# First expert round of a routed layer: its rows by a one-hot product instead of a gather, and two experts' loads issued at other places

## Chip, core and metric

The kernel runs on one core of one Trainium2 chip. The metric is the device time of one execution in microseconds (us). TensorE (PE) multiplies matrices into PSUM, VectorE (DVE), ScalarE (ACT) and GpSimd (POOL) work element by element, and SyncE (SP) issues most transfers; 16 DMA engines carry them. All engines run at the same time and wait for one another through semaphores. The two levels of TensorE's clock are 1.2 and 2.4 GHz; the profile gives the granted clock as a share of the higher one.

## What is computed

One decoder layer for 512 prompt tokens and 8 sample tokens, 520 in all, width 1024: a mixing sub-layer, cross-attention into 256 memory tokens, and a mixture of experts. All is float32. Only the last part matters here:

```python
xt = rms_norm(x, norm_g)                              # 520 x 1024
g_idx = argmax(xt @ router_g + b)                     # 1 of 4 groups
top_v, top_i = top_k(e_logits of that group, 2)       # 2 of its 8 experts
top_w = softmax(top_v) * p_g
for g in range(4):                                    # 32 experts in all, each 1024 -> 256 -> 1024
    act = silu(xt @ exp_w1[g]) * (xt @ exp_w3[g]) * comb[:, g]
    out = out + act @ exp_w2[g]
y = rms_norm(x + out, final_g)
```

Each expert has 3 MiB of weights (w1, called the gate here, w3, the up half, and w2, the down half, 1 MiB each), 96 MiB for all 32.

## The kernel before

Up to about 382 us the two earlier sub-layers run. The last of it is the output projection `wo` of the attention, cut into units of one weight block and one half of the tokens; the end of each unit increments `mm_ready`. TensorE then turns the result from columns into rows: `t00` to `t41`, two halves for each of the five token tiles (four of 128, one of 8). ScalarE copies them out of PSUM as `x2`, which stays on chip, and stores the same rows in DRAM as `x_rows` (L1013 to L1020).

**Routing.** From the router's logits VectorE finds for every token its two experts (`who`, `both`, to L1547). Each expert has a place in the order of work and a block of rows ("slots"). TensorE and VectorE then hand small matrices to and fro: sums over tokens (`count`), the rank of each expert by its number of tokens (`rank`), the first slot and capacity by rank (`block`), overflow (`starts`), the expert at each place (`place`), and for every token its slot. From that VectorE builds one-hot matrices `row_hot` and `hot_no` (L1624 to L1629), and TensorE multiplies them (`listed`, L2187) into the list `ids` of the tokens in each slot. A second, longer list product, `slot_lists`, gives each slot its norm factor and weight (`of_slot`). VectorE then works out how many extra turns there are (L1662 to L1672) and raises `pass_ready`.

**Rounds.** Slots come in rounds of 128 rows. `ROUNDS` names 14: a round holds one, two or four experts; rounds 9 and 12 hold four. A loop adds two more rounds for each turn. The first seven places are fixed, so round 0 always holds experts 0 and 1, with 64 rows (`CAP`) each. For round q TensorE transposes the 128 gathered rows `xe` (`gathered_columns`, L2206), which ScalarE (left half) and VectorE (right half) copy with the norm's gain as `xeT`; multiplies by w1 (`gate_ready`), then by w3 (`hid_ready`) (`hidden`, L2214); transposes the next round's rows; transposes the gated activations (`act_columns`); and multiplies by w2 (`down`), after which `y_done` rises. VectorE adds the result to the row buffer and GpSimd scatters it to DRAM (`y_rows`). At the end, the two rows of each token are read back, added and normed.

**Getting the rows.** GpSimd gathers them from `x_rows` by an indirect transfer into one of four buffers `xe`. The gather for round q+2 is issued in round q. That of round 1 takes its indices from `gids`, made from `ids`. Round 0 has a short cut, since its experts are known: a sum over tokens gives each token's position among those of experts 0 and 1 (`first_pos`), VectorE makes the one-hot `first_hot` (L1560), TensorE multiplies it by the tokens' numbers (L2165), and VectorE makes the indices `first_gids` (L1573). The gather then starts once `x_rows` is stored. While they wait, TensorE runs filler matmuls on a matrix of ones (`kept_busy`): 2, 20, 6 and 4 calls.

**Weights.** Seven slots (`RING`) hold one expert each. SP's list orders the experts' transfers; each wait in it holds back all that follows. Experts 0, 1, 6 and 2 are loaded during `wo`, expert 3 after the last unit of `wo`, expert 4 after the rows are turned and stored (L690, L691), the gate and up halves of expert 5 after the first gather has landed (L694). From there on, the gate half of a coming expert waits for the gate matmuls of the round that frees its slot, the up half for its up matmuls, the down half for its down product. `load_down(5, 5)` waits for the slot lists, as its place in memory is that of `row_hot`. Place 7 and 8 follow round 0.

The lines that the prediction's steps touch: SP L686 to L714, ACT L1013 to L1045, DVE L1547 to L1672, PE L2155 to L2270, POOL L2380 to L2408.

Of the kernel before, what the change touches and what calls it, by code (L numbers as in the profile page):

```python
# [29 lines left out]
P = 128  # L30
# [42 lines left out]
ROUTE_BY_PE = {"first_pos": 1, "count": 2, "rank": 3, "block": 4, "starts": 5, "place": 6, "ids": 7, "of_slot": 8}  # L73
ROUTE_BY_DVE = {"first_hot": 2, "less": 3, "at_place": 4, "at_rank": 5, "over": 6}
# [3 lines left out]
NO_TOKEN = 1 << 10  # L78
# [97 lines left out]
def trunk_kernel(nc, a, outs):  # L176
# [6 lines left out]
    with ExitStack() as ctx:  # L183
# [87 lines left out]
        first_gids = sb("first_gids", [P, 1], I32)  # L271
        first_no = sb("first_no", [P, NT, 2], F32R)
        token_no = sb("token_no", [P, NT])
# [108 lines left out]
        first_hot = at("first_hot", [P, NT, 2, CAP], F32R, s_at + 2560)  # L382
# [107 lines left out]
        xe_landed = [sem(f"xe_landed{i}") for i in range(ROWS)]  # L490
        xt_done = sem("xt_done")
# [79 lines left out]
        def _(sp):  # L571
# [114 lines left out]
            load_down(1, 1)  # L686
            sp.wait_ge(mm_ready, len(MM_ORDER))
            load_gate_up(3, 3)
            load_down(3, 3)
            sp.wait_ge(ta_ready, len(TA_ORDER))  # L690
            sp.wait_ge(x_stored, 16 * NT)  # L691
            load_gate_up(4, 4)
            load_down(4, 4)
            sp.wait_ge(xe_landed[0], 16)  # L694
# [7 lines left out]
            for q, places in enumerate(ROUNDS):  # L702
                coming = [p + RING for p in places if p + RING < FIXED]
                if coming:
                    which = [expert_at(p) for p in coming]
                    for h, free in enumerate((gate_ready, hid_ready)):
# [55 lines left out]
        def _(act):  # L762
# [249 lines left out]
            for j, (t0, n) in enumerate(TILES):  # L1012
                if j == NT - 1:  # L1013
                    act.wait_ge(g_dif, 1)
                    act.activation(g_ex[:], g_ex[:], ACT.Exp).then_inc(g_exp, 1)
# [4 lines left out]
                act.dma_start(x_rows[t0:t0 + n, :], x2[0:n, j, :]).then_inc(x_stored, 16)  # L1020
            act.wait_ge(g_dif, 2)
# [52 lines left out]
        def _(dve):  # L1074
# [536 lines left out]
            link(dve.tensor_copy(slot_f[:], slot_i[:]))  # L1611

# [134 lines left out]
        def _(pe):  # L1747
# [466 lines left out]
            def hidden(q, j, loads, old=True, between=None):  # L2214
# [6 lines left out]
                for h, ready in enumerate((gate_ready, hid_ready)):  # L2221
# [8 lines left out]
                    if between and h == 0:  # L2230
                        between()
# [267 lines left out]
```

## Time and profile before

| | |
|---|---|
| time, median of 3 runs | 662.4 us (660.29 to 665.14) |
| time of the profiled execution | 664.04 us |
| its span | 662.2 us |
| PE busy | 600.6 us (91%), 4918 matmul records |
| DVE, ACT, POOL busy | 325.1, 186.5, 71.2 us |
| DMA | 179.46 MB, mean 271 GB/s |
| mean granted clock of TensorE | 0.964 |

The times of all rows are of the profiled execution, counted from the start of its span; its time is 1.8 us longer than the span. The busy share of TensorE counts fillers as work. Among the 40 slices of the page, the DMA engines are at 9 tenths or more from the 27th to the 37th.

### The profile page before, as it was taken

What the parts mean: (1) busy time and instruction counts of PE and PEld (TensorE: products, weight loads), DVE (VectorE), ACT (ScalarE), POOL (GpSimd) and SP (SyncE); (2) the same over time, 40 slices, a digit from 0 to 9 for tenths busy, and PEclk for the clock granted to TensorE, in tenths of its full rate; (3) what the DMA queues carried; (4) which work ended last, traced back from release to release, by engine and by line L of the source; (5) the groups of instructions that cost most, each with busy time, mean ns of one, the idle gap of its engine ahead of it and who ended that gap; (6) DMA issues with size and microseconds to landing.
All of it is one profiled execution on the core that took longest, in us unless ns stands there. A gap on an engine that the chain in (4) does not pass through costs nothing.

```text
span 662.2 us, 11996 instructions
## 1 busy us (share of the span) xinstructions
PE 600.6 (91%) x4918; PEld 478.8 (72%) x4918; DVE 325.1 (49%) x668; ACT 186.5 (28%) x319; POOL 71.2 (11%) x144
## 2 busy tenths in 40 slices
PE   9999999999999999998999999998998999588930
PEld 8999997677899999983778878554655656246610
DVE  5669799889644464676713165322212212111116
ACT  6423223345734344436003060111011011000203
POOL 1000000000002200000303111211111121102010
PEclk9999999999999999999999988999999999979975
DMA  8863210326554323769769588899999999999936
GB/s 324 308 263 94 98 65 2 131 86 219 162 171 157 118 74 129 255 238 381 272 249 409 235 320 333 355 411 418 417 420 419 421 418 420 420 420 420 386 123 279
DMA packets 35523, 179.46 MB, mean 271 GB/s; under 512 B 8967, under 2 KB 10407, under 8 KB 16645
## 3 DMA queue, kind: packets, MB, share of 16 engines
q1 hardware_dynamic: 26461, 163.46, 63.0%
q0 software_dynamic: 5600, 12.76, 5.1%
q10 hardware_dynamic: 3408, 2.48, 1.1%
q8 instruction: 39, 0.64, 0.4%
q14 instruction: 15, 0.12, 0.1%
HBM read 172.85 MB, written 15.61 MB: 285 GB/s over the span
## 4 chain that ended last, share of the span: by engine, by line
PE 73%; DMA 11%; issue 5%; SPq 5%; DVE 4%; ACT 2%; POOL 0%; DVEq 0%; ACTq 0%; POOLq 0%
PE ps L2227 13%; PE ps L1778 13%; PE ps L1780 12%; PE ps L1779 12%; PE ps L2256 7%; DMA w<-exp_w 4%; PE ps L1774 4%; PE ps L1892 3%; SPq L660 3%; DMA raw<-x_prompt 2%; DMA q_rows<-q_s 2%; DMA qb<-q_rows 2%; PE ps L1849 1%; PE ps L2058 1%; SPq L669 1%
## 5 line engine op out<-in xcount | busy, mean ns | idle before, releaser
L1778 PE MATMUL ps<-xH,w_h 128*128 128x260 f32 x480 | 138.4, 288 | 0.4 <-DVE xL L1416 0.3
L1780 PE MATMUL ps<-xL,w_h 128*128 128x260 f32 x480 | 135.6, 283 | 0.0
L1779 PE MATMUL ps<-xH,w_l 128*128 128x260 f32 x480 | 135.5, 282 | 0.0
L2227 PE MATMUL ps<-w,xeT 128*64 128x256 f32 (+2 forms) x1024 | 117.3, 392 | 9.1 <-DMA w<-exp_w 7.0
L2227 PEld LDWEIGHTS ps<-w,xeT 128*64 128x64 f32 (+2 forms) x1024 | 81.4, 140 | 48.6 <-issue 21.8
L1778 PEld LDWEIGHTS ps<-xH,w_h 128*128 128x128 f32 x480 | 90.3, 188 | 5.1 <-issue 4.3
L1779 PEld LDWEIGHTS ps<-xH,w_l 128*128 128x128 f32 x480 | 90.4, 188 | 0.3 <-issue 0.2
L1780 PEld LDWEIGHTS ps<-xL,w_h 128*128 128x128 f32 x480 | 90.4, 188 | 0.0
L1097 DVE TENSOR_TENSOR w_l<-raw,w_h 128x2048 fp32r<-128x2048 f32 x27 | 61.8, 2289 | 27.6 <-ACT w_h L780 27.5
L2256 PE MATMUL ps<-w,aT 128*64 128x512 f32 (+2 forms) x256 | 60.3, 628 | 16.0 <-DVE aT L1687 12.7
L780 ACT ACTIVATE w_h<-raw 128x2048 fp32r<-128x2048 f32 x27 | 51.6, 1910 | 21.4 <-PE ps L1780 19.5
L2256 PEld LDWEIGHTS ps<-w,aT 128*64 128x64 f32 (+2 forms) x256 | 19.3, 140 | 46.0 <-issue 32.6
L1680 DVE SCALAR_TENSOR_TENSOR gated<-ps,of_slot,silu 128x256 f32<-128x256 f32 x14 | 6.8, 484 | 93.3 <-PE ps L2227 93.3
L1694 DVE SCALAR_TENSOR_TENSOR xe<-ps,of_slot,xe 128x512 f32<-128x512 f32 x28 | 21.0, 751 | 46.3 <-PE ps L2256 46.3
L1030 ACT ACTIVATE xeT<-ps,gk 128x128 f32<-128x128 f32 x64 | 18.2, 367 | 88.2 <-PE ps L1774 88.2
L1780 PE MATMUL ps<-cL,w_h 128*128 128x260 f32 x128 | 36.2, 283 | 0.0
L1778 PE MATMUL ps<-cH,w_h 128*128 128x260 f32 x128 | 36.2, 283 | 0.0
L1779 PE MATMUL ps<-cH,w_l 128*128 128x260 f32 x128 | 36.0, 282 | 0.0
L1038 ACT ACTIVATE silu<-ps,of_slot 128x256 f32<-128x256 f32 x14 | 6.6, 473 | 101.4 <-PE ps L2227 85.5
L1402 DVE CUSTOM_DVE_ANT_0 ttr_out<-raw,qb 128x256 f32<-128x256 f32 x64 | 27.1, 424 | 8.5 <-DMA qb<-q_rows 6.7
L2391 POOL DMA_INDIRECT y_rows<-xe,ids x14 | 14.2, 1011 | 154.9 <-DVE xe L1694 154.9
L1191 DVE SCALAR_TENSOR_TENSOR cLf<-glu,cols,cLf 128x512 f32<-128x512 f32 x40 | 27.9, 744 | 0.1
(375 smaller groups left out, 865.6 us busy)
## 6 DMA issues: line engine op xcount, KB each, us to landing
w<-exp_w SPq DMA_DIRECT2D x96, 1024.0 KB, 23.2
raw<-weights SPq DMA_DIRECT2D x27, 1024.0 KB, 5.2
raw<-caches SPq DMA_DIRECT2D x16, 1024.0 KB, 6.0
qb<-q_rows POOLq DMA_DIRECT2D x4, 1024.0 KB, 7.5
yr<-y_rows SPq DMA_DIRECT2D x4, 1024.0 KB, 8.2
xT<-x_turned SPq DMA_DIRECT2D x4, 520.0 KB, 6.8
raw<-x_prompt SPq DMA_DIRECT2D x4, 512.0 KB, 11.8
x_rows<-x ACTq DMA_DIRECT2D x4, 512.0 KB
```

Of the source, the lines that this page charges most:

```text
L660: sp.dma_start(dst[:, h:h + 1, :], src[bass.ds(e, 1)].rearrange("o p f -> p o f")).then_inc(w13_in[h][s], 16)
L780: act.activation(w_h[n % 2][:], slot[:], ACT.Copy).then_inc(h_ready, 1)
L1097: dve.tensor_tensor(w_l[n % 2][:], slot[:], w_h[n % 2][:].bitcast(F32), ALU.subtract).then_inc(l_ready, 1)
L1191: ins = dve.scalar_tensor_tensor(conv[:, c, 0:SEQ], src, w, conv[:, c, 0:SEQ], ALU.mult, ALU.add)
L1402: last = dve.tensor_tensor_reduce(ttr_out[:], keys[:, (2 * s4 + t) * XH_DIM:(2 * s4 + t + 1) * XH_DIM], qb[h % 2][:, s, :], 1.0, 0.0, ALU. ...
L1694: dve.scalar_tensor_tensor(half, mm[1][:, b, :], weight, half, ALU.mult, ALU.add).then_inc(y_ready, 1)
L1774: return pe.transpose(out, src, ident[0:n, 0:n])
L1778: pe.matmul(out, h1, h2, start=start, stop=False)
L1779: pe.matmul(out, l1, h2, start=False, stop=False)
L1780: return pe.matmul(out, h1, l2, start=False, stop=stop)
L2227: last = pe.matmul((mm[0][half, j, 0:FF], ta[1][half, 0:FF])[h], xeT[j][:, k, half], w13[s][:, h, k, :], start=k == 0, stop=k == KT_D - 1)
L2256: last = pe.matmul(mm[1][half, b, :], aT[:, k, half], w2s[s][:, k, c], start=k == 0, stop=k == 1)
```

## The change

The gather of round 0 and what made its indices go. In their place:

- VectorE makes `first_not`, -1024 where a token goes to expert 0 or 1 and else 0. An identity matmul adds it to the positions, and VectorE, by adding 1024 and comparing with the slot number, makes a one-hot `first_hot` in two operations of [128, 5, 64], one for each expert.
- TensorE multiplies `first_hot` by the rows in `x2`, in two halves of 512 columns with five matmuls each, into the two `ta` banks (`rows_of_first`). The `rank` matmul stands between the two. ScalarE copies each half into `xe[0]`. TensorE transposes `xe[0]` into the same two banks, after the `place` matmul, and ScalarE alone copies all eight blocks as `xeT[0]`.
- `block` goes ahead of the position matmuls. The list product (`row_lists`) moves from ahead of round 0 to between its gate and its up matmuls, and the slot lists from there to behind the up matmuls. All fillers from `first` on go, 32 calls.
- SP orders: the gate half of place 3 (the fourth expert) right behind `wo`'s unit (5, 1), its rest and the gate half of place 4 (the fifth) behind the last unit, the rest of place 4 behind the turned rows, no longer behind their store. The gate and up halves of place 5 wait for both row products. The order of experts is copied out before the slot one-hots are made. `load_down(5, 5)` stands behind the up halves of places 7 and 8 and no longer behind their gate halves.
- ScalarE takes the exponential of the group logits after the last rows, not before the fifth tile's.

The diff, cut to its core (`NO_TOKEN` was 1024, and `NOT_HERE` is):

```diff
-ROUTE_BY_PE = {"first_pos": 1, "count": 2, "rank": 3, "block": 4, "starts": 5, "place": 6, "ids": 7, "of_slot": 8}
-ROUTE_BY_DVE = {"first_hot": 2, "less": 3, "at_place": 4, "at_rank": 5, "over": 6}
+ROUTE_BY_PE = {"count": 1, "rank": 2, "block": 3, "starts": 4, "place": 5, "ids": 6, "of_slot": 7}
+ROUTE_BY_DVE = {"first_not": 1, "first_hot": 2, "less": 3, "at_place": 4, "at_rank": 5, "over": 6}
...
             load_down(1, 1)
+            load_half(3, 3, 0)
             sp.wait_ge(mm_ready, len(MM_ORDER))
-            load_gate_up(3, 3)
+            load_half(3, 3, 1)
             load_down(3, 3)
+            load_half(4, 4, 0)
             sp.wait_ge(ta_ready, len(TA_ORDER))
+            load_half(4, 4, 1)
+            load_down(4, 4)
             sp.wait_ge(x_stored, 16 * NT)
-            load_gate_up(4, 4)
-            load_down(4, 4)
-            sp.wait_ge(xe_landed[0], 16)
+            sp.wait_ge(first_rows, 2)
             load_gate_up(5, 5)
...
-                        if q == 0 and h == 0:
+                        if q == 0 and h == 1:
...
-                if j == NT - 1:
-                    act.wait_ge(g_dif, 1)
-                    act.activation(g_ex[:], g_ex[:], ACT.Exp).then_inc(g_exp, 1)
                 for b in range(2):
                     src = take(f"t{j}{b}")
                     act.activation(x2[0:n, j, 512 * b:512 * b + 512], src[0:n, :], ACT.Copy).then_inc(ta_used, 1)
                 act.wait_ge(ta_used, TA_AT[f"t{j}1"] + 1)
                 act.dma_start(x_rows[t0:t0 + n, :], x2[0:n, j, :]).then_inc(x_stored, 16)
+            act.wait_ge(g_dif, 1)
+            act.activation(g_ex[:], g_ex[:], ACT.Exp).then_inc(g_exp, 1)
...
+            for b in range(2):
+                act.wait_ge(first_rows, b + 1)
+                act.activation(xe[0][:, 512 * b:512 * b + 512], ta[b], ACT.Copy).then_inc(ta_used, 1)
             act.wait_ge(r_in, 48)
-            columns_left(0, 0, False)
-            act.wait_ge(gids_ready, 3)
+            for k in range(KT_D):
+                act.wait_ge(*((first_rows, 3), (xt_done, 1))[k // 4])
+                last = act.activation(xeT[0][:, k, :], ta[k // 4][:, (k % 4) * P:(k % 4 + 1) * P], ACT.Copy,
+                                      scale=gk[:, k:k + 1])
+                if k % 4 == 3:
+                    last.then_inc((xa_ready, xv_ready)[k // 4], 1)
+            act.wait_ge(gids_ready, 2)
...
+            dve.tensor_scalar(first_not[:], both[:, :, 0:2], -float(NOT_HERE), None, ALU.mult).then_inc(route_by_dve, 1)
...
-            token_b = token_no[:].rearrange("p (t o) -> p t o", o=1).broadcast_to([P, NT, 2])
-            dve.tensor_tensor(first_no[:], both[:, :, 0:2], token_b, ALU.mult).then_inc(route_by_dve, 1)
-            dve.wait_ge(route_by_pe, ROUTE_BY_PE["first_pos"])
-            first_pos = tv[TV_AT["first"] % 2][:, 0:2 * NT].rearrange("p (u o) -> p u o", o=1).broadcast_to([P, 2 * NT, CAP])
-            first_n = row_to[:, 0:CAP].rearrange("p (o r) -> p o r", o=1).broadcast_to([P, 2 * NT, CAP])
-            dve.tensor_tensor(first_hot[:].rearrange("p t e r -> p (t e) r"), first_n, first_pos,
-                              ALU.is_equal).then_inc(route_by_dve, 1)
+            first_pos = take("first")[:, 0:2 * NT].rearrange("p (t e) -> p t e", e=2)
+            first_n = row_to[:, 0:CAP].rearrange("p (o r) -> p o r", o=1).broadcast_to([P, NT, CAP])
+            for e in range(2):
+                pos_e = first_pos[:, :, e:e + 1].broadcast_to([P, NT, CAP])
+                dve.scalar_tensor_tensor(first_hot[:, :, e, :], pos_e, float(NOT_HERE), first_n, ALU.add,
+                                         ALU.is_equal).then_inc((tv_used, route_by_dve)[e], 1)
...
-            src = take("first")
-            for e in range(2):
-                rows = slice(CAP * e, CAP * e + CAP)
-                dve.tensor_scalar(first_gids[rows], src[rows, 16 + e:17 + e], float(NO_TOKEN), None,
-                                  ALU.add).then_inc((gids_ready, tv_used)[e], 1)
...
+            dve.wait_ge(route_by_pe, ROUTE_BY_PE["place"])
+            dve.tensor_copy(order[0:1, 0:EXPERTS], mm[0][0:1, 1, EXPERTS:2 * EXPERTS]).then_inc(order_ready, 1)
...
+            dve.wait_ge(first_rows, 2)
...
-            pe.matmul(first[:, 2:2 * NT], ones[:], run_sum[:, :, 0:2], start=False, stop=True).then_inc(route_by_pe, 1)
+            pe.matmul(first[:, 2:2 * NT], ones[:], run_sum[:, :, 0:2], start=False, stop=False)
+            pe.wait_ge(route_by_dve, ROUTE_BY_DVE["first_not"])
+            pe.matmul(first[:, 0:2 * NT], ident[:], first_not[:].rearrange("p t e -> p (t e)"), start=False,
+                      stop=True).then_inc(tv_ready, 1)
             pe.matmul(mm[0][:, 0, 0:EXPERTS], ones[:], run_sum[:, 3, :], start=True, stop=False)
             pe.matmul(mm[0][:, 0, 0:EXPERTS], ones[0:NS, :], both[0:NS, 4, :], start=False, stop=True)
             pe.matmul(mm[0][0:EXPERTS, 0, EXPERTS:EXPERTS + 1], run_sum[:, 3, :], ones[:, 0:1], start=True, stop=False)
             pe.matmul(mm[0][0:EXPERTS, 0, EXPERTS:EXPERTS + 1], both[0:NS, 4, :], ones[0:NS, 0:1], start=False,
                       stop=True).then_inc(route_by_pe, 1)
             pe.wait_ge(route_by_dve, ROUTE_BY_DVE["first_hot"])
-            for j, (_, n) in enumerate(TILES):
-                last = pe.matmul(first[:, 16:18], first_hot[0:n, j].rearrange("p e r -> p (e r)"), first_no[0:n, j, :],
-                                 start=j == 0, stop=j == NT - 1)
-            last.then_inc(tv_ready, 1)
-            kept_busy(mm[1][:, 1, 0:P], 2)
...
+            pe.wait_ge(ta_used, len(TA_ORDER))
+
+            def rows_of_first(b):
+
+                for j, (_, n) in enumerate(TILES):
+                    last = pe.matmul(ta[b], first_hot[0:n, j].rearrange("p e r -> p (e r)"), x2[0:n, j, 512 * b:512 * b + 512],
+                                     start=j == 0, stop=j == NT - 1)
+                last.then_inc(first_rows, 1)
+
+            rows_of_first(0)
             pe.wait_ge(route_by_dve, ROUTE_BY_DVE["less"])
             pe.matmul(mm[0][:, 1, 0:EXPERTS], ones[0:EXPERTS, :], less[:], start=True, stop=True).then_inc(route_by_pe, 1)
+            rows_of_first(1)
...
             out = open_tv("pos")
...
-            pe.wait_ge(ta_used, len(TA_ORDER))
-            kept_busy(ta[1][:, 0:P], 20)
-            listed(mm[1][:, 0, P:P + LIST], lambda n, i, j: hot_no[0:n, i, j, :])
+            pe.wait_ge(ta_used, len(TA_ORDER) + 2)
+            rows = xe[0][:].rearrange("s (p k) -> s k p", k=KT_D)
+            for k in range(KT_D):
+                last = turn(ta[k // 4][:, (k % 4) * P:(k % 4 + 1) * P], rows[:, k, :])
+                if k % 4 == 3:
+                    last.then_inc((first_rows, xt_done)[k // 4], 1)
+
+            def row_lists():
+
+                listed(mm[1][:, 0, P:P + LIST], lambda n, i, j: hot_no[0:n, i, j, :])
...
-            def hidden(q, j, loads, old=True, between=None):
+            def hidden(q, j, loads, old=True, lists=()):
...
+                if not lists:
+                    pe.wait_ge(xv_ready, q + 1)
...
+                        if lists and (h, k) == (0, KT_D // 2):
+                            pe.wait_ge(xv_ready, q + 1)
...
-                    if between and h == 0:
-                        between()
+                    if lists:
+                        lists[h]()
...
-            kept_busy(ta[1][:, 0:P], 6)
             pe.wait_ge(tv_used, len(TV_ORDER))
-            gathered_columns(0, 1)
-            kept_busy(ta[1][:, 0:P], 4)
             for q in range(PAIRS):
-                hidden(q, q % 2, slots_of(q), q >= 2, slot_lists if q == 0 else None)
+                hidden(q, q % 2, slots_of(q), q >= 2, (row_lists, slot_lists) if q == 0 else ())
                 if q + 1 < PAIRS:
-                    gathered_columns((q + 1) % ROWS, (q + 1) // ROWS + 1)
+                    gathered_columns((q + 1) % ROWS, (q + 1) // ROWS + int((q + 1) % ROWS > 0))
...
-            pool.wait_ge(xe_zero, 2)
+            pool.wait_ge(xe_zero, 1)
             pool.wait_ge(x_stored, 16 * NT)
             pool.wait_ge(gids_ready, 1)
-            pool.wait_ge(tv_used, TV_AT["first"] + 1)
-            gather(0, first_gids[:])
-            pool.wait_ge(gids_ready, 2)
             gather(1, gids[:, 1:2])
```

## Rows read from the trace of the kernel before

**Rows 1.** Stretches: length; busy us and records of each engine; granted clock, DMA share, GB/s.

```profile
373.00:382.30 9.30, 9.30 (x80) 8.60 (x79) 1.28 (x3) 1.23 (x2) 1.30 (x1) 1.00 0.11 27
382.30:396.80 14.50, 13.58 (x93) 11.12 (x90) 10.12 (x52) 9.52 (x18) 1.84 (x2) 0.85 0.96 359
396.80:402.80 6.00, 6.00 (x29) 5.60 (x28) 4.09 (x18) 0.00 (x0) 1.13 (x1) 0.50 0.72 263
402.80:413.60 10.80, 10.40 (x92) 9.16 (x92) 5.10 (x16) 1.14 (x4) 1.00 (x1) 1.00 0.94 367
413.60:415.60 2.00, 2.00 (x18) 1.48 (x14) 0.00 (x0) 1.10 (x1) 0.00 (x0) 1.00 0.01 2
415.60:571.80 156.20, 145.65 (x1084) 88.86 (x1083) 38.55 (x70) 19.54 (x61) 26.82 (x27) 1.00 1.01 416
576.00:584.00 8.00, 5.24 (x52) 2.91 (x56) 0.00 (x0) 0.00 (x0) 0.00 (x0) 0.57 1.02 415
```

**Rows 2.** Chain of waits, in order of time: start us, us, what.

```profile
405.70 1.32 PE ps L2193 x10
...
409.54 1.15 ACT xeT L1030 x4
...
410.73 3.67 PE ps L2227 x32
...
417.20 3.60 PE ps L2227 x32
420.80 1.10 PE ps L1774 x8
...
423.00 3.65 PE ps L2256 x16
...
559.60 29.72 DMA w<-exp_w
...
589.46 5.34 PE ps L2256 x32
```

**Rows 3.** Waits from 500 to 640 us: engine, line, for what: us, times, longest.

```profile
PE ps L2227 <- DMA w<-exp_w: 7.0, 1, 7.0
...
PE ps L2256 <- DMA w<-exp_w: 3.3, 1, 3.3
```

**Rows 4.** Timeline of TensorE: start us, us, engine, line, operation, shapes, count.

```profile
396.02 0.90 PE L2172 MATMUL ps<-both,upper 128*128 128x160 f32 x2
...
399.31 6.39 PE L1849 MATMUL ps<-ones 128*128 128x128 f32 x40
...
603.56 3.70 PE L2256 MATMUL ps<-w,aT 128*128 128x512 f32 x8 [0.52 <-DVE aT L1687]
```

**Rows 5.** Timeline of VectorE.

```profile
393.43 0.82 DVE L1560 TENSOR_TENSOR first_hot<-row_to,ps 128x640 fp32r<-128x640 f32 x1 [0.74 <-PE ps L2157]
...
398.44 0.23 DVE L1593 COPY first<-ps 128x64 f32<-128x64 f32 x1 [1.26 <-PE ps L2177]
...
403.48 1.55 DVE L1629 TENSOR_TENSOR row_hot<-row_to,slot_f 128x640 fp32r<-128x640 f32 x2
...
417.24 0.21 DVE L1661 COPY of_slot<-ps 128x52 f32<-128x52 f32 x1 [7.06 <-PE ps L2193]
...
419.80 0.14 DVE L1672 CAST more<-loops 1x1 int32<-1x1 f32 x1
420.93 0.48 DVE L1680 SCALAR_TENSOR_TENSOR gated<-ps,of_slot,silu 128x256 f32<-128x256 f32 x1 [0.99 <-PE ps L2227]
```

**Rows 6.** GpSimd's timeline; gathers to landing (gids, first); the software queue.

```profile
408.45 1.00 POOL L2385 DMA_INDIRECT xe<-x_rows,gids  x1 [8.97 <-DVE gids L1648]
...
DMA to landing us min/median/max: 5.9/10.6/11.4
...
xe<-x_rows,first_gids POOLq DMA_INDIRECT x1, 8.1
...
q0 software_dynamic: 5600, 12.76, 5.1%
```

More of the change, by code:

```diff
@@ L77 @@
 NOBODY = 1 << 20
-NO_TOKEN = 1 << 10
+NOT_HERE = 1 << 10
 STATIC_KEY = 1 << 20
@@ L270, in trunk_kernel @@
         fin_ss = sb("fin_ss", [P, NT])
-        first_gids = sb("first_gids", [P, 1], I32)
-        first_no = sb("first_no", [P, NT, 2], F32R)
-        token_no = sb("token_no", [P, NT])
+        first_not = sb("first_not", [P, NT, 2])
         cHf = at("cHf", [P, 8, T], F32, ch_at)
@@ L381, in trunk_kernel @@
         hot_two = at("hot_two", [P, 2, NT, 2, LIST], F32, s_at + 2560)
-        first_hot = at("first_hot", [P, NT, 2, CAP], F32R, s_at + 2560)
+        first_hot = at("first_hot", [P, NT, 2, CAP], F32, s_at + 2560)
         run_sum = at("run_sum", [P, NT - 1, EXPERTS], F32, ch_at + 6912)
@@ L490, in trunk_kernel @@
         xe_landed = [sem(f"xe_landed{i}") for i in range(ROWS)]
+        first_rows = sem("first_rows")
         xt_done = sem("xt_done")
@@ L1640, in _ @@
                               columns_of(wgt[:]), ALU.mult).then_inc(rs_hot_ready, 1)
-            dve.wait_ge(route_by_pe, ROUTE_BY_PE["place"])
-            dve.tensor_copy(order[0:1, 0:EXPERTS], mm[0][0:1, 1, EXPERTS:2 * EXPERTS]).then_inc(order_ready, 1)
             dve.wait_ge(route_by_pe, ROUTE_BY_PE["ids"])
@@ L1657, in columns_right @@
                 dve.tensor_tensor(xeT[j][:, 4:8, :], tv[1].rearrange("p (k t) -> p k t", k=4), gk_b, ALU.mult).then_inc(xv_ready, 1)
-            columns_right(0, 0, False)
             dve.wait_ge(route_by_pe, ROUTE_BY_PE["of_slot"])
@@ L2163, in _ @@
             pe.wait_ge(route_by_dve, ROUTE_BY_DVE["first_hot"])
-            for j, (_, n) in enumerate(TILES):
-                last = pe.matmul(first[:, 16:18], first_hot[0:n, j].rearrange("p e r -> p (e r)"), first_no[0:n, j, :],
-                                 start=j == 0, stop=j == NT - 1)
-            last.then_inc(tv_ready, 1)
-            kept_busy(mm[1][:, 1, 0:P], 2)
+            pe.wait_ge(ta_used, len(TA_ORDER))
[5 more added lines that the diff above has]
+            rows_of_first(0)
             pe.wait_ge(route_by_dve, ROUTE_BY_DVE["less"])
             pe.matmul(mm[0][:, 1, 0:EXPERTS], ones[0:EXPERTS, :], less[:], start=True, stop=True).then_inc(route_by_pe, 1)
+            rows_of_first(1)
+            pe.wait_ge(route_by_dve, ROUTE_BY_DVE["at_rank"])
+            pe.matmul(mm[1][:, 0, 0:EXPERTS], con[:, 1:2].broadcast_to([EXPERTS, P]), at_rank[:], start=True, stop=True)
+            pe.matmul(mm[1][:, 0, EXPERTS:2 * EXPERTS], con[:, 2:3].broadcast_to([EXPERTS, P]), at_rank[:], start=True,
+                      stop=True).then_inc(route_by_pe, 1)
             out = open_tv("pos")
@@ L2174, in _ @@
                       stop=True).then_inc(tv_ready, 1)
-            pe.wait_ge(route_by_dve, ROUTE_BY_DVE["at_rank"])
-            pe.matmul(mm[1][:, 0, 0:EXPERTS], con[:, 1:2].broadcast_to([EXPERTS, P]), at_rank[:], start=True, stop=True)
-            pe.matmul(mm[1][:, 0, EXPERTS:2 * EXPERTS], con[:, 2:3].broadcast_to([EXPERTS, P]), at_rank[:], start=True,
-                      stop=True).then_inc(route_by_pe, 1)
             pe.wait_ge(route_by_dve, ROUTE_BY_DVE["over"])
@@ L2212, in gathered_columns @@
                 last.then_inc(xt_done, 1)
-            def hidden(q, j, loads, old=True, between=None):
+            def hidden(q, j, loads, old=True, lists=()):
                 pe.wait_ge(xa_ready, q + 1)
-                pe.wait_ge(xv_ready, q + 1)
+                if not lists:
+                    pe.wait_ge(xv_ready, q + 1)
                 if old:
@@ L2364, in _ @@
                       allow_small_or_imprecise_dtypes=True)
-            pool.iota(token_no[:], pattern=[[P, NT]], base=-NO_TOKEN, channel_multiplier=1,
-                      allow_small_or_imprecise_dtypes=True)
             pool.iota(part_no[:], pattern=[[0, 1]], base=0, channel_multiplier=1,
@@ L2379, in _ @@
             pool.wait_ge(tv_ready, TV_AT["r2"] + 1)
-            pool.memset(xe[0][:], 0.0).then_inc(xe_zero, 1)
             pool.memset(xe[1][:], 0.0).then_inc(xe_zero, 1)
@@ L2404, in _ @@
                 pool.memset(xe[i][:], 0.0).then_inc(xe_zero, 1)
-            pool.wait_ge(xe_zero, ROWS)
+            pool.wait_ge(xe_zero, ROWS - 1)
             for q in range(PAIRS):
```

## The prediction

> **What bounds the kernel now.** I read the stretches first, since one busy share for the whole span would hide that the limit changes. While the last projection runs, from 373.0 to 382.3 us, the 16 DMA engines are 0.11 busy. Then they are nearly full, but they run dry once more: from 413.6 to 415.6 us they are 0.01 busy. From 415.6 to 571.8 us they are at 1.01 and 416 GB/s while TensorE still has gaps [rows 1]. The chain of waits says who sets the end: near 560 us it leaves TensorE and goes through a weight transfer for 29.72 us, and only from 589.46 us is it TensorE again [rows 2]. The waits name the place: round 12, the second with four experts, waits 7.0 us for its up halves and 3.3 us for its down weights [rows 3]. So TensorE reaches round 12 some 10.3 us before the weight stream lets it through. The end follows the **weight stream**, and the stream is full from 415.6 us on. What counts is when it restarts, and how much it stands idle afterwards.
>
> Why does it restart at 415.6? Ring slots 0 and 1 come free when round 0's gate matmuls end. These start at 410.73 and take 3.67, so they end at 414.40 [rows 2], and data flows 1.2 us later. I call that end G. All weights ordered before it (experts 3, 4 and the gate and up halves of 5) have landed by then, as the dry stretch shows. It follows that **loading experts 3 and 4 sooner is worth nothing by itself**: it makes the dry stretch before G longer. The first gather's traffic goes the same way (the software queue took 5.1% of the span, 33.8 us, for 34 gathers and scatters [rows 6], so 1.0 us each).
>
> **Part 1: where G goes.** Before, the gather took 8.1 us from issue to landing [rows 6] and TensorE passed the time with fillers. In its place come, on TensorE, two products of five 128x512 f32 matmuls. Each matmul in f32 leaves two records, and eight such records took 3.70 us [rows 4], so one product (10 records) costs 4.6 us and both 9.25 at full clock. Step by step:
> - One-hot ready. Before, the operation started at 393.43 and took 0.82 [rows 5]. Now one thin matmul (the shift by NOT_HERE) is ahead of it, some 0.35 us, and two operations of half the size do it, 1.0 together by my estimate: ready at 394.8. The small product of token numbers and the two index operations on VectorE go, which about pays for that on VectorE.
> - Product 0 to 399.4, the rank matmul 0.35, product 1 to 404.4. The rank matmul is behind product 0 now, but VectorE's answer (at_rank, over) is ready long before product 1 ends.
> - The thin matmuls (block, positions, starts, place): 396.02 to 399.31 before, 3.3 us at granted clock 0.50 [rows 1, 4]. I take half of that at full clock, 1.7 (bounds 1.7 and 3.3): 406.1.
> - Half of the eight transposes (1.1 for eight [rows 2]), then four copies on ScalarE, 1.15 [rows 2]: the gate starts near 407.9 and ends at 411.6. The second half's copies run beside its first matmuls.
>
> So G would be 411.6, **2.8 us earlier, at full clock**. But the granted clock was 0.50 from 396.8 to 402.8, with thin matmuls before it and fillers ahead of its return [rows 1]; 0.50 and 1.00 are the levels 1.2 and 2.4 GHz. The stretch ahead of 396 stays thin up to 394.8, so I expect the fall again, now under the products, and a return sooner, since dense work starts at 394.8 and not at 399.3. If 3.4 us of it are at half clock, 1.7 us are lost; if all up to 402.8, 3.3 us. A second fall after the new thin stretch (position matmuls, transposes, wait for ScalarE, no fillers now) would cost the gate up to 1.6; I take half, 0.8. My value is G = 414.1, so dG = -0.3. Bounds: -2.8 (full clock) and +2.1 (3.3 + 1.6 - 2.8).
>
> The rest of part 1 I cost at nothing. VectorE's row_hot is ready 7.4 us after product 1 (6.6 from 398.44 to the end of the pair at 403.48 [rows 5], and 0.8 for the block matmul and the order copy), just before the list product needs it at G + 0.7. ScalarE's exponential moved behind the last x copies, the memset that is gone, and the order copy moved up (0.17 us on VectorE) lie beside TensorE's 9 us. Load 5 now waits for product 1: ordered by 406 to 409, its 2 MiB take 5.0 us at 416 GB/s and land before G + 1.2. The x_rows stores share the engines with 2 MiB more, but their reader, gather 1, comes later.
>
> **Part 2: the new wait.** Gather 1 needs the row lists. Before, the list product was done at 407.02, ahead of the gate [rows 2], the gather was issued 1.43 us later, at 408.45 [rows 6], and had landed when TensorE came at 420.8 [rows 2]. Now the lists stand behind the gate: product 1.3, the same 1.43, and 0.4 for VectorE's queued work ahead of the ids, so it is issued at G + 3.15. TensorE has only the up half (3.6) and the slot lists (2.8, from 414.40 to 417.20 [rows 2]) to do, until G + 7.7. The landing time is the unknown: shortest of the later gathers 5.9 us, median 10.6, longest 11.4, the first gather 8.1 [rows 6]. That one was issued, like this one, about a microsecond behind fresh weight transfers, so I take 8.1: landed at G + 11.2, a **wait of 3.5 us on TensorE**. Behind it stand round 1's transposes (1.1), round 0's activation columns and the down product: it starts at G + 13.4 and ends at G + 17.05, against 426.65, G + 12.25, before [rows 2]. VectorE's own chain (of_slot to the loop count 2.7, gated 0.5 [rows 5], after G + 7.7) is ready at G + 11.0, a hair under that wait. It is the next in line should the gather be quick.
>
> Who waits for round 0's down? SP, which orders the down weights of experts 7 and 8 behind it, and everything behind those in its queue. After G the stream has five transfers of 1 MiB, 2.5 us each, and gather 1: dry at G + 1.2 + 12.5 + 1.0 = G + 14.7. It restarts at G + 17.05 + 1.1 = G + 18.15. Idle 3.45 us; gather 2's 1.0 falls into the gap, gather 1's 1.0 has moved behind G and evens it out. A wait of that length can drop the clock again (0.57 at 576 to 584, after the 7.0 us wait [rows 1, 3]): plus 1.0, bounds 0 and 1.7.
>
> **Sum.** Stream: -0.3 + 3.45 + 1.0 = +4.1 us. TensorE is late as well (down ends 5.5 us later) but had 10.3 us in hand at round 12, so the stream's delay passes to the end whole. The profiled execution had a span of 662.2 us and a time of 664.04; it would read 668. The median of the three runs is 662.4, so the forecast is **666.5 us**.
>
> For the landing, the Trainium skill ("DMA: Bandwidth & Descriptors", Anatomy of one DMA) has a fit of 2.0 us plus bytes over 436 GB/s, which for half a megabyte is an estimate of 3.2 us. By that rule there is no wait for the gather, VectorE's chain decides, and the sum is that of the first rival; the shortest landing here, 5.9 us, disagrees with it.
>
> **Rivals.**
> - **No wait and full clock.** The products keep the clock up and gather 1 lands in 5.9 us. G is at 411.6, VectorE's chain sets the down product (ends at G + 15.65), the stream idles 2.05: -2.8 + 2.05 = -0.75, 661.7 us. For it: the products are denser than the fillers. Against: the 1 us of dense work before 396 follows a thin stretch. Chance 0.2.
> - **The clock falls each time.** Half clock under the products to 402.8 and under the gate (dG +2.1), gather 1 at 11.4 behind a full queue (+3.3), the down product at half clock (+1.7): 2.1 + 3.45 + 3.3 + 1.7 = +10.5, 673 us. For it: both falls stand in the profile, and the weight queue is fuller than at the first gather. Against: all three must come together. Chance 0.22. The Trainium skill ("TensorE: Matmul & The Clock Gate", Why this matters for your kernels) says idle gaps between bursts of matmuls send the clock back to half; round 12 agrees.
> - **The stream never runs dry**, the case on the other side. It decides if G comes before the stream empties. From 382.3: three transfers 7.5, stores 6.4 (14.5 us at 0.96, less those three [rows 1]), two transfers 5.0, two more 5.0: 406.2. With G at 405.0 or earlier and no gap afterwards, all is gained from 415.6 back to 406.2, up to 9.4 us, 653 us; half way, 657.5. For it: every hole that the edit aims at is in the profile. Against: two products alone, at full clock, end at 404.4, with 7.2 us from there to G. It needs products at under half my price. Chance 0.1.
>
> **Numbers.** Forecast 0.48, rivals 0.2, 0.22 and 0.1. A measurement of this kernel tells about 1% (6.6 us) from no change. Faster by over that: 0.1. Slower: the second rival and the upper edge of my case, 0.26. Within: 0.64. The range takes in my case with dG and the landing at their bounds, the first rival with 2 to 3 us for the spread of runs (660.3 to 665.1) and most of the clock rival: 659 to 673.
>
> **What would show it.** In the changed kernel's profile: ten records of product 0 in about 4.6 us (6 to 7 if the clock falls); gate end at 412 to 416 us; TensorE waiting 2 to 6 us for xe before its second set of transposes; DMA dry once before G and once more before round 0's down ends; round 12 still waiting for weights. The forecast is wrong if the gate ends before 409, if gather 1 lands within 5 us, or if round 12 no longer waits, since then TensorE's own lateness sets the end.

## The result, and the profile after

The changed kernel takes 665.53 us (median of 16 runs, 661.61 to 670.1) against 662.45 us (median of 16, 658.22 to 667.07): ratio 1.0048, 95% interval 1.0027 to 1.0069. It is slower by 1.8 to 4.6 us, inside the 1% that the prediction called no change. Its profiled execution took 662.79 us, near the low end of its runs, and that of before 664.04, above its median, so spans must not be compared. I measure instead from **W**, the end of the last router matmul, which no part of the change has touched: 382.69 us before (382.05 + 0.64), 381.17 after (380.53 + 0.64). Times "from W" below are such differences.

TensorE's timeline of the changed kernel (start us, us, line, operation, shapes, records, idle time before it), from the products to round 0's down:

```profile
393.05 4.75 PE L2175 MATMUL ps<-x,first_hot 128*128 128x512 f32 x10 [0.17 <-DVE first_hot L1568]
...
397.87 4.75 PE L2175 MATMUL ps<-x,first_hot 128*128 128x512 f32 x10
...
404.31 1.16 PE L1777 MATMUL ps<-ident,xe 128*128 128x128 f32 x8
406.36 3.67 PE L2249 MATMUL ps<-w,xeT 128*64 128x256 f32 x32 [0.89 <-issue]
409.97 1.58 PE L2205 MATMUL ps<-hot_no,row_hot 128*128 128x32 f32 x10
411.48 3.67 PE L2249 MATMUL ps<-w,xeT 128*64 128x256 f32 x32
415.08 2.86 PE L2205 MATMUL ps<-hot_two,row_hot 128*128 128x64 f32 x20
420.44 1.97 PE L1777 MATMUL ps<-ident,xe 128*128 128x128 f32 x8 [2.50 <-DMA xe<-x_rows,gids]
...
423.53 5.51 PE L2278 MATMUL ps<-w,aT 128*64 128x512 f32 x16 [0.69 <-DVE aT L1690]
```

The gate ends at 410.03, 28.86 from W, against 31.71 before [rows 2]: 2.85 us earlier. Then the order turns. TensorE waits 2.50 us for gather 1, and what follows is slow: the eight transposes take 1.97 us for 1.10 before, the down product 5.51 for 3.65 [rows 2]. It ends 47.87 from W, against 43.96: 3.9 us later.

The weight stream in the changed kernel, cut at its dry stretches (columns as in rows 1):

```profile
400.40:403.60 3.20, 3.20 (x13) 1.65 (x11) 0.00 (x0) 0.60 (x1) 0.00 (x0) 1.00 0.02 8
409.40:411.40 2.00, 2.00 (x16) 1.53 (x12) 1.88 (x8) 1.28 (x1) 0.00 (x0) 1.00 0.05 16
411.40:426.20 14.80, 11.61 (x71) 7.60 (x73) 4.87 (x17) 1.62 (x5) 3.98 (x4) 0.81 0.95 377
426.20:430.20 4.00, 4.00 (x26) 1.71 (x24) 1.50 (x2) 0.00 (x0) 0.00 (x0) 0.86 0.18 27
430.20:571.00 140.80, 131.22 (x950) 79.86 (x949) 32.67 (x55) 17.79 (x55) 22.36 (x22) 1.00 1.01 417
```

It is dry ahead of place 5's load, dry once more ahead of the gate's end, as before, and restarts 1.4 us behind it. New is the fourth row: 4 us at 0.18, until round 0's down product lets the next down loads go. Behind that it is as full as before. Round 12 still waits for weights, so the stream still sets the end (waits from 500 to 640 us):

```profile
PE ps L2249 <- DMA w<-exp_w: 4.7, 1, 4.7
...
PE ps L2278 <- DMA w<-exp_w: 3.0, 1, 3.0
```

These were 7.0 and 3.3 [rows 3]: TensorE's lateness has shrunk them.

### The profile page after: what moved, and what is told of

Its sections match the earlier page's. It is cut to its first block, busy times and chain, and to the rows that moved or that the text cites. A ratio compares the mean times of both kernels' runs of the same rounds, so it can differ in the third digit from the quotient of the medians.

```text
span 661.0 us, 11901 instructions
## 1 busy us (share of the span) xinstructions
PE 597.6 (90%) x4871; PEld 470.5 (71%) x4871; DVE 323.7 (49%) x666; ACT 188.9 (29%) x325; POOL 69.3 (10%) x141
## 4 chain that ended last, share of the span: by engine, by line
PE 70%; DMA 12%; DVE 6%; issue 5%; SPq 4%; ACT 1%; POOL 0%; DVEq 0%; ACTq 0%; POOLq 0%
PE ps L1781 13%; PE ps L2249 12%; PE ps L1783 12%; PE ps L1782 12%; PE ps L2278 7%; DMA w<-exp_w 5%; PE ps L1777 4%; PE ps L1895 3%; SPq L659 2%; DMA raw<-x_prompt 2%; DMA q_rows<-q_s 2%; DMA qb<-q_rows 1%; PE ps L2175 1%; PE ps L2061 1%; DMA xe<-x_rows,gids 1%
```

## The experiments

The theory: the end follows the moment from which the weight stream is full, and TensorE has time in hand at round 12. There are two main rivals: the end follows TensorE, or the transfers pulled ahead count by themselves. Each row of the table is one measurement of a kernel, with one profile. It gives, from that profile, the times from W of the gate's end, of the end of round 0's down product ("down 0 end"), and of **R12**, the start of round 12's down product. In all rows but the last, TensorE waits for weights just before R12, so R12 shows when the stream lets it through. Then comes the ratio to the kernel before with its interval. The changed kernel and its version with 20 fillers were measured twice.

| kernel | gate end | down 0 end | R12 | ratio |
|---|---|---|---|---|
| before | 31.71 | 43.96 | 206.77 | 1 |
| changed | 28.86 | 47.87 | 208.34 | 1.0048 (1.0027 to 1.0069) |
| early loads only | 31.53 | 43.79 | 206.61 | 0.9999 (0.9976 to 1.0022) |
| late lists only | 30.03 | 48.45 | 209.93 | 1.0051 (1.0026 to 1.0077) |
| changed, no early loads | 28.87 | 47.57 | 207.95 | 1.0036 (1.0011 to 1.0061) |
| changed, wait filled | 28.88 | 47.90 | 209.47 | 1.0042 (1.0017 to 1.0066) |
| changed, gate later | 32.35 | 50.87 | 212.54 | 1.0086 (1.0056 to 1.0117) |
| changed, 20 fillers in round 5 | 30.56 | 49.15 | 210.79 | 1.0074 (1.0051 to 1.0097) |
| changed, again | 30.55 | 49.12 | 210.73 | 1.0044 (1.0013 to 1.0074) |
| changed, 20 fillers, again | 29.82 | 48.53 | 210.20 | 1.0049 (1.0032 to 1.0065) |
| changed, reordered | 35.53 | 47.78 | 210.57 | 1.0013 (0.9993 to 1.0033) |
| before, trimmed | 29.72 | 41.98 | 204.67 | 0.9981 (0.9961 to 1.0001) |
| before, swapped | 31.50 | 43.75 | 206.53 | 0.9962 (0.9942 to 0.9981) |
| changed, 60 fillers in round 5 | 28.88 | 48.53 | 213.16 | 1.0079 (1.0048 to 1.0110) |

### The two halves of the change

**Early loads only**: the kernel before with SP's order alone.

```diff
             load_down(1, 1)
+            load_half(3, 3, 0)
             sp.wait_ge(mm_ready, len(MM_ORDER))
-            load_gate_up(3, 3)
+            load_half(3, 3, 1)
             load_down(3, 3)
+            load_half(4, 4, 0)
             sp.wait_ge(ta_ready, len(TA_ORDER))
+            load_half(4, 4, 1)
+            load_down(4, 4)
             sp.wait_ge(x_stored, 16 * NT)
-            load_gate_up(4, 4)
-            load_down(4, 4)
```

> The kernel before with one part of the change alone: the gate half of place 3 behind the unit of wo, the rest of it with the gate half of place 4 behind the last unit, the rest of place 4 behind the turned rows. My theory: the weight stream runs dry before round 0's gate ends in any case, so nothing is gained: ratio 1.000, within 1 us, and the dry stretch ahead of the gate grows from 2.0 to about 4 us or more. The rival, that every transfer pulled ahead shortens the stream: 1 MiB more is moved before the last unit and the wait for the stored rows goes, 2.5 to 4 us faster (0.994 to 0.996).

Measured: 0.9999, and R12 0.16 us earlier with a gate end 0.18 us earlier. The transfers pulled ahead are worth nothing. The idle time of the stream grew, but not where the expectation had it: ahead of the gate's end it stayed at 1.5 us (from 411.9 to 413.4 us at 0.09 busy), and a new dry stretch stands ahead of place 5's load, 0.11 busy from 400.1 to 405.4 us, since that load still waits for the first gather.

**Late lists only**: the kernel before, its gather kept, with the lists where the change puts them. Not in this cut of the diff: `load_down(5, 5)` moves as in the change, and VectorE copies the right half of round 0's `xeT` before it waits for the lists.

```diff
-            listed(mm[1][:, 0, P:P + LIST], lambda n, i, j: hot_no[0:n, i, j, :])
...
-                hidden(q, q % 2, slots_of(q), q >= 2, slot_lists if q == 0 else None)
+                hidden(q, q % 2, slots_of(q), q >= 2, (row_lists, slot_lists) if q == 0 else ())
```

> The kernel before, gather of round 0 kept, with the other part of the change alone: the row lists behind the gate of round 0, the slot lists behind its up half, place 5's down load behind the up loads. My theory: the gate ends 1.3 us earlier, since the list product stood ahead of it, but gather 1 is issued some 3 us after the gate's end, TensorE waits 2 to 3 us for it, the clock falls, the down product of round 0 ends some 19 us after the gate and the stream runs dry before that: -1.3 + 5.5 = about 4 us slower (1.006). The rival, that the lists' place costs nothing because round 12 has 10 us in hand for it, and the change's cost is in the one-hot product: 1 us faster to no change.

Measured: 1.0051, as large a loss as that of the change, with none of its row products. Its timeline of TensorE:

```profile
409.09 3.67 PE L2229 MATMUL ps<-w,xeT 128*64 128x256 f32 x32 [0.40 <-ACT xeT L1030]
...
420.89 1.16 PE L1774 MATMUL ps<-ident,xe 128*128 128x128 f32 x8 [0.21 <-DMA xe<-x_rows,gids]
423.90 0.71 PE L1774 MATMUL ps<-ident,gated 128*128 128x128 f32 x2 [1.86 <-DVE gated L1680]
425.13 6.05 PE L2258 MATMUL ps<-w,aT 128*64 128x512 f32 x16 [0.52 <-DVE aT L1687]
```

The gather landed in 5.1 us here (issued at 415.71), so TensorE hardly waited for it. It waited 1.86 us for VectorE instead, whose chain from the slot lists to `gated` was the next in line, and the down product ran 6.05 us at the fallen clock.

**No early loads**: the changed kernel with the SP lines above undone.

> The changed kernel with the loads of places 3 and 4 ordered as before (place 3 whole behind the last unit, place 4 whole behind the stored rows). My theory: these 6 MiB and place 5's 2 MiB still land before the stream restarts behind round 0's gate, only with a shorter dry stretch ahead of it: as the changed kernel, 3 us over the kernel before (1.003 to 1.007). The rival, that the early loads carry part of the change's gain: 2.5 us or more slower than the changed kernel (1.0085 or above).

Measured: 1.0036, its interval around the changed kernel's 1.0048, and gate end and down end within 0.3 us of it. So both ways round: the early loads do nothing, the place of the lists costs. But here nothing was left over. The expectation had a shorter dry stretch ahead of the gate's end, and there was none: the DMA engines are 0.95 busy from 404.0 to 409.8 us, and the gate ends at 409.77. With a gate any earlier than this, the order of these loads could begin to count; no run shows that.

### Doses: what does a delay cost, and where?

**Gate later**: 20 fillers ahead of round 0's gate in the changed kernel.

```diff
             pe.wait_ge(tv_used, len(TV_ORDER))
+            kept_busy(tv[0][:, 0:P], 20)
             for q in range(PAIRS):
```

> The changed kernel with 20 filler matmuls (4.4 us at full clock) on TensorE just ahead of round 0's gate matmuls: a dose. My theory, the end follows the moment at which the stream restarts: all of it comes out at the end, 4.4 us over the changed kernel, about 670 (1.0115). The rival, TensorE's 7.7 us of waits at round 12 absorb it: as the changed kernel, 665.5 (1.005).

Measured: 1.0086, 0.0038 or 2.5 us over the changed kernel; gate end 3.5 us later (0.9 us of the 4.6 fell into the wait for ScalarE), down end 3.0, R12 4.2. About 7.5 us over before were expected and 5.7 measured (3.7 to 7.8), so the value is short, though the interval takes in the expected one. The delay did reach the end, and the rival, no loss over the changed kernel, is not borne out.

**20 fillers in round 5**, ahead of its gate, in the changed kernel:

```diff
                 if old:
                     pe.wait_ge(gated_ready, q - 1)
+                if isinstance(q, int) and q == 5:
+                    kept_busy(mm[0][:, j, 0:P], 20)
```

> The changed kernel with the same 20 filler matmuls as in the dose, but ahead of round 5's gate matmuls, where the weight queue is long. My theory: TensorE loses 4.4 us there and waits 4.4 us less at round 12 (7.7 us down to about 3.3), and the end stays where the changed kernel has it (1.005, within 1 us). The rival, that the end follows TensorE: 4.4 us over the changed kernel (1.0115).

Measured: 1.0074, 1.7 us over the changed kernel, neither the one nor the other. In its profile the clock had fallen under product 0 (6.45 us for 4.75), long before the fillers, which is not their doing. So it was measured again, beside the changed kernel and a threefold dose.

> The changed kernel once more, beside the next two on the same chip: 1.003 to 1.007.

> The 20 fillers ahead of round 5's gate again (4.5 us), beside the changed kernel itself. My theory, TensorE has 7.7 us in hand there: within 1 us of the changed kernel in this call. The rival, that a part of the delay reaches the end all the same: 1.5 us or more over it.

> 60 fillers at the same place (13.5 us). My theory: the first 7.7 us are absorbed by round 12's waits, the rest comes out at the end: 5 to 6 us over the changed kernel. The rival, that the end follows TensorE there: 13.5 us over it.

Measured: the changed kernel 1.0044 (1.0013 to 1.0074), 20 fillers 1.0049 (1.0032 to 1.0065), 60 fillers 1.0079 (1.0048 to 1.0110). By these ratios, 0.3 us of 4.6 reach the end, and 2.3 of 13.6. The intervals are 1 to 2 us either side, so the ratios alone do not tell 0.3 us from the rival's 1.5. The profiles do. The clock fell under product 0 in the second profile of the changed kernel too:

```profile
394.75 6.45 PE L2175 MATMUL ps<-x,first_hot 128*128 128x512 f32 x10 [0.18 <-DVE first_hot L1568]
...
426.79 5.21 PE L2278 MATMUL ps<-w,aT 128*64 128x512 f32 x16 [0.69 <-DVE aT L1690]
...
593.61 5.34 PE L2278 MATMUL ps<-w,aT 128*32 128x512 f32 x32 [4.26 <-DMA w<-exp_w]
```

So it matches the first profile with 20 fillers up to round 0 (gate end 30.55 and 30.56, down end 49.12 and 49.15), and R12 is 210.73 without the fillers and 210.79 with them: 4.6 us of TensorE's time in round 5 moved it by 0.06 us. TensorE's timeline at round 12, with 20 fillers (again) and, in the second block, with 60:

```profile
576.82 7.62 PE L2251 MATMUL ps<-w,xeT 128*32 128x256 f32 x128
...
592.64 5.95 PE L2280 MATMUL ps<-w,aT 128*32 128x512 f32 x32 [6.87 <-DMA w<-exp_w]
```

```profile
584.66 7.62 PE L2251 MATMUL ps<-w,xeT 128*32 128x256 f32 x128
...
594.49 3.64 PE L2280 MATMUL ps<-w,aT 128*32 128x512 f32 x32 [0.87 <-DVE aT L1690]
```

With 60 fillers no weight is waited for at round 12. TensorE had more in hand than the waits add up to, since they also drop the clock: the 64 up records after the wait take 6.30 us in the changed kernel, and about 4.0 here (7.62 for 128, less 3.66). Waits of 7.7 and 2.3 us of slow matmuls make 10, and 13.6 less 10 is 3.6 us; 5 to 6 were expected. But this dose did a second thing. The gate matmuls of round 5 free slots of the ring, and while the fillers (480.79 to 494.35) held them back, the weight stream ran dry:

```profile
494.60:500.00 5.40, 5.40 (x54) 3.60 (x52) 0.00 (x0) 0.47 (x1) 0.00 (x0) 1.00 0.40 115
```

That is 3.2 us of the stream's time (5.4 at 0.40 busy), and R12 is 3.1 us later than round 0's down end alone would put it. The two accounts give nearly the same, so this run does not say which of them set the end. The run with 20 fillers has no such stretch.

### The clock under the wait

**Wait filled**: 11 fillers in the changed kernel between the slot lists and the transposes for round 1.

```diff
+                if q == 0:
+                    kept_busy(tv[0][:, 0:P], 11)
```

> The changed kernel with 11 filler matmuls (2.4 us) on TensorE between the slot lists and the transposes that wait for gather 1, in the idle time there. My theory: they cost nothing, and keep the clock up for the transposes and the down product of round 0, which then ends 2 to 2.8 us sooner; the stream restarts by as much sooner: about 662.7, 0.2 us either side of the kernel before, 2 to 2.8 us under the changed one. The rival, that the clock's fall there is hidden by round 12's wait: as the changed kernel, 665.5 (1.005).

```profile
419.49 2.72 PE L1852 MATMUL ps<-ones 128*128 128x128 f32 x22
423.05 1.16 PE L1777 MATMUL ps<-ident,xe 128*128 128x128 f32 x8 [0.84 <-DMA xe<-x_rows,gids]
...
425.32 5.35 PE L2278 MATMUL ps<-w,aT 128*64 128x512 f32 x16 [0.87 <-DVE aT L1690]
```

Measured: 1.0042, no gain that can be told. The transposes kept the clock, but gather 1 took 8.0 us to land (issued at 415.01) and not 7.0. From the end of the fillers, 422.2, to 425.3 us TensorE was busy for 1.41 of 3.10 us, the clock fell behind that, and the down product still ran at half of it. The experiment did not take away what it meant to, so how much of the loss is the clock's stays with the durations: 0.9 and 1.9 us in the changed kernel.

### Other orders

**Reordered**: the one-hot product kept, product 1 behind the `place` matmul, row lists ahead of the gate, slot lists between gate and up.

```diff
-            rows_of_first(1)
...
             pe.matmul(mm[0][0:1, 1, EXPERTS:2 * EXPERTS], part_no[0:EXPERTS, 0:1], at_place[:], start=True,
                       stop=True).then_inc(route_by_pe, 1)
+            rows_of_first(1)
...
+            row_lists()
             for q in range(PAIRS):
-                hidden(q, q % 2, slots_of(q), q >= 2, (row_lists, slot_lists) if q == 0 else ())
+                hidden(q, q % 2, slots_of(q), q >= 2, (slot_lists, None) if q == 0 else ())
```

> The changed kernel with another order on TensorE: product 1 behind the place matmul, so that VectorE makes the slot one-hots beside it; the row lists ahead of round 0's gate; the slot lists between gate and up half, with place 5's down load behind the gate loads, as before the change. My theory: the gate ends about 1.2 us earlier than in the kernel before (1.6 later than in the changed one), gather 1 is issued some 2 us ahead of the gate's end and costs no wait, round 0's down ends about 12.3 us after the gate, and the stream does not run dry behind it: 1.2 us faster than before, 661 (0.998), 4 us faster than the changed kernel. The rival, that the one-hot product itself costs the time: still slower than before (1.003 or more).

```profile
394.58 6.45 PE L2175 MATMUL ps<-x,first_hot 128*128 128x512 f32 x10 [0.17 <-DVE first_hot L1568]
...
404.06 7.38 PE L2175 MATMUL ps<-x,first_hot 128*128 128x512 f32 x10
```

Measured: 1.0013, 2.3 us under the changed kernel but not faster than before. The expected 0.998 was missed, and so was the rival's 1.003 or more. In its profile, the slowest of its twelve runs (668.0 us), the clock fell under both products, 4.3 us in all, and the gate ended 3.8 us later than before. The other half of the expectation held: the down product ends 12.25 us after the gate, no dry stretch follows, and R12 is 3.80 us later, to 0.02 the delay of the gate.

**Trimmed**: the kernel before without the 6 fillers between the list product and round 0's transposes.

> The kernel before, its gather kept, without the 6 fillers between the list product and round 0's transposes. The gather has landed by then (406.43 us, the list product ends at 407.02), so the gate should end 1.4 us earlier and gather 1 is still in time. My theory, the end follows the restart of the stream, the other way round: 1.4 us faster (0.998, 661). The rival, that only a delay shows and the stream has nothing to gain: 1.000.

Measured: 0.9981, gate end 1.99 (1.4 expected) and R12 2.10 us earlier. In the profile a gain passes as a loss does; the ratio's interval, 0.9961 to 1.0001, just takes in no change.

**Swapped**: the kernel before with its list product beside ScalarE's copies. Not in this cut: VectorE copies the right half of round 0's `xeT` before it waits for the lists.

```diff
-                if j == NT - 1:
-                    act.wait_ge(g_dif, 1)
-                    act.activation(g_ex[:], g_ex[:], ACT.Exp).then_inc(g_exp, 1)
...
                 act.dma_start(x_rows[t0:t0 + n, :], x2[0:n, j, :]).then_inc(x_stored, 16)
+            act.wait_ge(g_dif, 1)
+            act.activation(g_ex[:], g_ex[:], ACT.Exp).then_inc(g_exp, 1)
...
-            kept_busy(ta[1][:, 0:P], 20)
-            listed(mm[1][:, 0, P:P + LIST], lambda n, i, j: hot_no[0:n, i, j, :])
+            kept_busy(ta[1][:, 0:P], 18)
...
-            kept_busy(ta[1][:, 0:P], 6)
             gathered_columns(0, 1)
-            kept_busy(ta[1][:, 0:P], 4)
+            listed(mm[1][:, 0, P:P + LIST], lambda n, i, j: hot_no[0:n, i, j, :])
```

> The kernel before, its gather kept, with three small edits: ScalarE's exponential behind the last x copies (as in the change), 18 fillers for 20 ahead of round 0's transposes and none behind, and the list product behind these transposes, beside ScalarE's copies. The rows are stored about 1 us earlier, the first gather lands about 1 us earlier, and the gate ends 2.5 to 3.2 us earlier. Gather 1 is issued about a microsecond before the gate's first matmuls are done and costs no wait. My theory: 2.5 to 3.2 us faster than before (0.995 to 0.996, 659.5), which beats both kernels. The rival, as in the reordered kernel: the clock falls under the thinner work and takes it back (1.000).

```profile
406.99 1.12 PE L1773 MATMUL ps<-ident,xe 128*128 128x128 f32 x8 [1.39 <-DMA xe<-x_rows,first_gids]
407.86 1.56 PE L2192 MATMUL ps<-hot_no,row_hot 128*128 128x32 f32 x10
409.40 5.36 PE L2225 MATMUL ps<-w,xeT 128*64 128x256 f32 x32
```

Measured: 0.9962 (0.9942 to 0.9981), 2.5 us faster than before and 5.7 us faster than the changed kernel by the ratios: the best version here. In the profiled run, the slowest of its twelve, the fallen clock cost its gate 1.7 us (5.36 for 3.67), so its row in the table shows less than its median does: without the fall the gate would end 1.9 us earlier than before, by this estimate, where 2.5 to 3.2 were expected. Of the 2.5 us the 12 filler calls taken out have a part; which part, and which the moved list product, was not separated.

## Why the prediction was right, and where it was not

**What bounds the kernel: shown.** In all four kernels whose stream has no second dry stretch (early loads, reordered, trimmed, swapped) R12 moves with the gate's end: -0.18 and -0.16, +3.82 and +3.80, -1.99 and -2.10, -0.21 and -0.24 us. For those with one, the prediction's arithmetic applies. The stream has work until 14.7 us behind the gate of before, 46.41 from W, and goes on 1.2 us behind the down end (1.1 in the prediction); the difference is the delay. This gives 3.25, 2.7, 5.7, 3.95 and 3.3 for late lists, wait filled, gate later and 20 fillers twice; R12 moved by 3.16, 2.70, 5.77, 4.02 and 3.43. The rival that the end follows TensorE would have R12 move as the down end does, by 4.49, 3.94, 6.91, 5.19 and 4.57. For the changed kernel's first profile and the one without early loads the arithmetic gives 2.7 and 2.4, and R12 moved 1.6 and 1.2. What these two made up on the way was not found. It is not a trait of the kernel: in the changed kernel's second profile the arithmetic gives 3.91, and R12 moved 3.96.

**Early loads worth nothing: shown**, by adding them and by taking them away, for a gate that ends 28.9 us from W or later.

**The products: right.** 4.6 us expected, 4.75 measured. The first product started 11.9 us from W, with its one-hot just ready, where 12.1 was expected, the thin stretch took 1.7 us as forecast, and the gate's end at full clock, 411.6 in before's time, was 411.55.

**The clock ahead of the gate: mis-sized.** I took 2.5 us of loss off it and chose -0.3 us for the gate's end; in the changed kernel's first profile it was -2.85, in its second -1.16. One of the signs named, a gate end between 412 and 416 us, did not hold in the first: it was 410.03, or 411.55 in before's time. The fall came earlier (383.0 to 386.5, under the turning of the rows) and missed the products. In two of the later profiles of kernels with the change's own order (20 fillers at first, the changed kernel again) it hit product 0, 6.45 us for 4.75, the 1.7 us that I had named, and in one (20 fillers again) it took the gate from 3.67 to 4.62. Full clock ahead of the gate and a fall under a product both occur; which a run gets differs from run to run.

**The new wait: right in place and order.** Gather 1 was issued 3.35 us after the gate (3.15 expected) and landed in 7.0 (8.1 taken): a wait of 2.5 us for 3.5. The down product began 13.5 us after the gate (13.4). The fit of the Trainium skill ("DMA: Bandwidth & Descriptors", Anatomy of one DMA), an estimate of 3.2 us for such a gather, is contradicted again: 5.1, 7.0 and 8.0 us here, beside weight transfers.

**The clock behind the wait: too small.** 1.0 us taken, with 1.7 as bound; it was 0.9 on the transposes and 1.9 on the down product, as the clock stayed at half for 6.8 us:

```profile
420.60:427.40 6.80, 6.11 (x20) 3.08 (x22) 1.69 (x5) 1.14 (x4) 2.84 (x3) 0.51 0.73 286
```

The clock was granted in full until the wait ended at 420.44 and fell within half a microsecond of that. The Trainium skill ("TensorE: Matmul & The Clock Gate", Why this matters for your kernels) says that idle gaps between bursts of matmuls send the clock to half. This trace agrees in that a wait of 2.5 us, behind thin list products, stands ahead of the fall; that the wait caused it was not shown, since filling most of it did not keep the clock up, and the fall at 382.9 us in the same trace came with TensorE busy for all of the 5 us before it.

So the terms missed in opposite directions: the gate's end by 2.5 us, the wait by 1.0, both to the good, and the clock behind the wait by 1.8 to the bad. From the gate's end to the down end the changed kernel took 19.0 us, where the prediction's terms make 18.05. That the sum, +4.1 for a measured 3.1, is better than its parts is luck.

**The slack at round 12** was taken at 10.3 us less the lateness, which held; that the waits there cost clock too, and that the slack is larger by that, the prediction had not counted.

## What to carry to other kernels

Where transfers set the end, ask from which moment the queue is full for good, and which instruction's end that moment hangs on; transfers pulled ahead of a dry stretch only lengthen it, as long as there is one. A list that feeds a later gather belongs ahead of the work that can hide the gather's flight, even at the price of the first matmul: the gate ended 2.9 us earlier, and the down product behind it still 3.9 us later. Filler matmuls are free only until the input that they pass the time for is there; taking out 12 calls, with the list product moved beside another engine's copies, was worth 2.5 us, where replacing the gather was worth less than nothing.

## What the runs showed of the hardware

- A gather of 128 rows of 4 KB took 5.1 us from issue to landing in one run and 8.0 in another at nearly the same place; the gathers of the kernel before took 10.6 us in the median [rows 6].
- The granted clock fell with TensorE nearly always busy: in the kernel before it fell from full to half at 396.0 us, with TensorE busy for 3.96 of the 4.00 us before, under matmuls of 1 to 128 columns, and it was 0.50 over the 6 us from 396.8 with TensorE busy for all of them [rows 1]. Where it falls differs between runs of one kernel, and the time goes with it: over the changed kernel's 16 runs, time and mean clock have a correlation of -0.83, from 661.6 us at 0.971 to 670.1 at 0.966 and 669.1 at 0.960. So a good part of the spread of 8 us, which hides an edit of this size, goes with the clock. It is not so for every kernel: over the 12 runs of the swapped one the correlation is -0.02.
- In the one run where fillers stood in a wait (2.7 us of them), they kept the clock up for the eight transposes behind (1.16 us), but not for the down product (5.35 us for 3.65), which came 3.1 us after their end, with TensorE busy for 1.41 us in between.
